# Order of splits and sums in the projections of an RWKV-7 step: weight slabs one and two ahead of the squares of x

**Profile.** How to read it: one execution, slowest core, us unless ns; L and a number is a source line. 1 busy time by engine, 2 the same in 40 slices (tenths; PEclk the granted TensorE clock), 3 DMA queues, 4 the chain that set the end, 5 groups by cost and what they waited for, 6 DMA issues and landing times. The chain is left out here.

```text
span 1555.4 us, 34020 instructions; the slowest of 8 cores (1537.6 to 1555.4 us)
## 1 busy us (share of the span) xinstructions
PE 1341.4 (86%) x14149; PEld 1216.3 (78%) x14149; DVE 1008.4 (65%) x1986; ACT 670.6 (43%) x1268; POOL 406.7 (26%) x313
## 2 busy tenths in 40 slices
PE   5979999999868888888888888888786779899996
PEld 5979999998857677777676777777675659799996
DVE  4656545569447777777778787777766337577742
ACT  4211110123336566566656565666435214454531
POOL 1100000047513434333434343324253420200001
PEclk8979999999978999999999999999998759899998
DMA  5721221245320000000000000010100047255650
GB/s 166 217 73 60 82 68 51 71 127 175 121 87 2 23 24 24 24 24 24 4 22 24 24 24 24 24 35 2 39 8 1 8 140 222 82 203 176 209 171 29
DMA packets 81447, 113.33 MB, mean 73 GB/s; under 512 B 13520, under 2 KB 64976, under 8 KB 81296
## 3 DMA queue, kind: packets, MB, share of 16 engines
q1 hardware_dynamic: 81296, 111.16, 23.6%
HBM read 92.53 MB, written 18.61 MB: 71 GB/s over the span
## 5 line engine op out<-in xcount | busy, mean ns | idle before, releaser
L1133 DVE TENSOR_TENSOR b_x<-b_pB,f_space 128x512 f16<-128x512 f32 (+1 forms) x246 | 158.0, 672 | 63.3 <-PE b_pB L1495 62.6
L63 PE MATMUL a_pp<-a_xh,a_wh 128*128 128x280 f32 (+1 forms) x512 | 164.2, 321 | 11.0 <-DVE a_raw L454 5.3
L65 PE MATMUL a_pp<-a_xh,a_wl 128*128 128x280 f32 (+1 forms) x512 | 161.3, 315 | 0.0
L64 PE MATMUL a_pp<-a_xl,a_wh 128*128 128x280 f32 (+1 forms) x512 | 161.2, 315 | 0.0
L1755 DVE TENSOR_TENSOR c_wl<-k_masked,c_wh 128x1024 fp32r<-128x1024 f32 (+1 forms) x76 | 99.2, 1308 | 43.7 <-ACT c_wh L1712 41.7
L1495 PE MATMUL b_pB<-b_t,b_ph 128*128 128x128 f16 (+1 forms) x984 | 94.8, 219 | 35.3 <-DVE b_x L1133 10.1
L1712 ACT ACTIVATE c_wh<-k_masked 128x1024 fp32r<-128x1024 f32 (+1 forms) x76 | 85.5, 1128 | 81.4 <-PE c_pb L65 30.0
L63 PE MATMUL a_pp<-f_xh,a_wh 128*128 128x384 f32 (+1 forms) x312 | 103.4, 331 | 11.8 <-DVE a_wl L228 11.3
L1495 PEld LDWEIGHTS b_pB<-b_t,b_ph 128*128 128x128 f16 (+1 forms) x984 | 59.4, 97 | 66.1 <-ACT b_t L967 28.4
L63 PEld LDWEIGHTS a_pp<-a_xh,a_wh 128*128 128x128 f32 x512 | 98.9, 193 | 14.2 <-DVE a_xl L405 5.0
L463 DVE SCALAR_TENSOR_TENSOR a_out<-a_dif,a_mu,a_raw 128x384 f32<-128x384 f32 (+2 forms) x85 | 80.7, 950 | 45.1 <-DMA s_fm<-a_out 36.9
(11 more groups left out here) (324 smaller groups left out, 3958.0 us busy)
## 6 DMA issues: line engine op xcount, KB each, us to landing
k_masked<-in_w_ffn_in SPq DMA_DIRECT2D x44, 512.0 KB, 3.8
a_wraw<-in_w_in SPq DMA_DIRECT2D x38, 512.0 KB, 4.7
f_space<-s_fm SPq DMA_DIRECT2D x14, 832.0 KB, 5.1
k_masked<-in_w_ffn_out SPq DMA_DIRECT2D x16, 704.0 KB, 5.3
s_fm<-a_out SPq DMA_DIRECT2D x52, 192.0 KB, 2.0
f_space<-in_xT SPq DMA_DIRECT2D x16, 384.0 KB, 8.1
s_fm<-a_out SPq DMA_DIRECT2D x33, 128.0 KB, 1.8
k_masked<-in_w_branch SPq DMA_DIRECT2D x8, 512.0 KB, 6.3
```

Source lines behind the costliest of these rows:

```text
L63: pe.matmul(out, lhs[0], rhs[0], start=first, stop=False)
L64: pe.matmul(out, lhs[0], rhs[1], start=False, stop=False)
L65: return pe.matmul(out, lhs[1], rhs[0], start=False, stop=last)
L1133: dve.tensor_tensor(x16[0:n, hs, 0:n], bank(pB, g % 2, n), lb, ALU.mult).then_inc(S["xm"], 1)
```

**Timings so far.**

- median of three runs: 1555.55 us
- the profiled execution's own time: 1557.37 us
- its span, slowest core (core 0): 1555.4 us
- spans of the cores: 1537.6 to 1555.4 us
- TensorE matmul busy: 1341.4 us, 86%
- VectorE, ScalarE, GpSimd busy: 1008.4, 670.6, 406.7 us
- core 0, 20 to 30 us: PE busy 6.02 of 10.00 us, granted clock 0.53
- core 0, 30 to 80 us: PE busy 9.53 us or more in each 10.00 us, granted clock 0.96 or more
- core 0, 80 to 100 us: PE busy 12.29 of 20.00 us, granted clock 0.64
- core 0, 100 to 320 us: PE busy 217.41 of 220.00 us
- one job of 24 matmuls, full clock: 4.16 us (same matmul of two jobs: 57.88 and 62.04)

**Computes.**

```python
def _rmsnorm(x, g):
    xf = x.astype(jnp.float32)
    y = xf * lax.rsqrt(jnp.mean(xf * xf, axis=-1, keepdims=True) + RMS_EPS)
    return (y * g.astype(jnp.float32)).astype(x.dtype)
...
def _block(x, shift_prev, wkv_prev, pool_prev, start_pos, v_first, vres, lw):
    ...
    xn = _rmsnorm(x, g_mix_pre)
    proj = jnp.einsum('btd,de->bte', xn, w_in)
    ps = proj[..., :D_SHIFT]
    ps_prev = jnp.concatenate([shift_prev[:, None, :].astype(ps.dtype), ps[:, :-1]], axis=1)
    mixed = (ps + (ps_prev - ps) * mu_shift).astype(f32)
    ...
```

**Modification.** On ScalarE the high parts of slabs one and two are written ahead of the squares of group zero, and `keep_row(0)` comes after slab seven rather than slab four. On VectorE the low parts of slabs one and two come ahead of the fold of group zero, and that of slab three ahead of the mean square. On VectorE also the low parts of x of group one are made behind slabs 7 to 10 of group zero, two parts behind each, where they were behind slabs 9 to 12. On TensorE the sums come behind slab two in group zero and slab one in the others (they were behind slab zero), and the spread behind slab four in group zero and slab three in the others (it was behind slab one).

```diff
             hi_x(0, (0, 1))
             hi_w(act, 0)
             hi_x(0, range(2, KB))
+            hi_w(act, 1)
+            hi_w(act, 2)
             squares(0)
-            for i in range(1, NST):
+            for i in range(3, NST):
                 hi_w(act, i)
-                if i == 4:
+                if i == 7:
                     keep_row(0)
...
-            fold(0)
             lo_w(dve, 1, wl_done)
             lo_w(dve, 2, wl_done)
+            fold(0)
+            lo_w(dve, 3, wl_done)
             mean_square(0)
-            lo_w(dve, 3, wl_done)
             dve.wait_ge(cons, landed(2))
             dve.wait_ge(ones_set, done(5))
             diagonal(0)
...
-                    for k in ((2 * i - 18, 2 * i - 17) if g == 0 else (i - 3,)):
+                    for k in ((2 * i - 14, 2 * i - 13) if g == 0 else (i - 3,)):
                         if 0 <= k < KB and i < NST:
                             lo_x(g + 1, k)
...
                 mm.then_inc(proj_done, 1)
-                if i == 0:
+                if i == (1 if g else 2):
                     sums(g)
-                if i == 1:
+                if i == (3 if g else 4):
                     spread(g)
```

**After the run.** About level: a run takes 0.39% less time than it did.

The change makes the kernel faster, by half of what was forecast: 1549.65 us median against 1556.17 us of the kernel before (20 runs of each), a ratio of 0.9961 (95% interval 0.9951 to 0.9971). Medians are of all executions; ratios, intervals and mean spans leave out the executions in which the cores of a die were slow at a lower clock. The profiled execution took 1551.42 us; its slowest core is core 3 with a span of 1549.5 us.

A forecast was written before the change was run, and what follows sets the result against it. It took TensorE as held twice in the first 100 us by square, fold, sums: 10.5 us earlier in group one, sums costing 1.5 back, fold waits giving 1, together 10; plus 2.5 for stores: 12.5 less, 1543 us, range 1536.5 to 1549.

The forecast's parts named there:

- the stores, for whose earlier landing it counted 2.5: Weights are asked for earlier, so stores may land earlier and win up to 6 us more; 2.5 us counted.
- Slab one starts near 20 us, 6.5 us earlier: Group zero on TensorE: splitting slabs one and two first lets slab one start near 20 instead of 26.56 us.
- Up to 0.5 us is lost for a late slab four: Group zero on TensorE: a late slab four takes up to 0.5 us off the about 6.5 us won at slab one.
- VectorE's timing behind 60 us is unchanged: VectorE's evacuations start some 5 us later but wait for stores, as at 60.37; its timing after that stays unchanged.
- it isn't kept by itself: The about 6.5 us won ahead of slab one in group zero is not kept; VectorE's last x split then decides.
- The x split two slabs earlier is worth 3.8 us: VectorE's last x split of group one ends about 3.8 us earlier, at 85.3 instead of 89.10 us.
- The later groups' fold waits are worth about 1 us: At the later groups' starts, some 1 us of TensorE's waits for the fold goes, all together.
- The way to the other side: Late x loads and evacuations slip VectorE's x splits 10 us or more, TensorE lacks buffers at slab six: about 1557; slower 0.03.

**Why the prediction was right in its direction and wrong in its size.**

The forecast was 1543 us (12.5 us less), range 1536.5 to 1549. Measured were 1549.65 us against 1556.17, a ratio of 0.9961 (0.9951 to 0.9971), 6.5 us less. The main cause of the shortfall is one collision in the new order of group zero. GpSimd's split of slabs five and seven now begins in the same microsecond as VectorE's diagonal, and two of the three diagonal writes took 2.25 and 2.39 us instead of 0.28, on every core. The first row, for which all evacuations wait, is kept at 43.4 us instead of 32.2 (mean of the cores); 5.2 of these 11.2 us come of the collision. With one wait added that makes GpSimd start behind the diagonal, the writes took 0.28 us each, and the kernel took 1543.83 us, a ratio to before of 0.9929 (0.9904 to 0.9955); the mean span of the cores fell from 1539.9 to 1535.8 us.

That this is the forecast's time is luck in part, as its terms were not met there either: the later groups brought 6.7 us where it had 1, the last group gave 3.1 us back, and the stores, for whose earlier landing it counted 2.5, let VectorE go on at 57.3 us against 57.7 before.

The other 6 us by which the row is late cost VectorE nothing visible. In the kernel before, VectorE's first evacuations ran into GpSimd's splits instead: a step of 0.62 us took 2.58 and a split of 1.22 us took 3.42. With GpSimd started right behind the diagonal those splits lie in VectorE's idle time, and VectorE gets past its long wait for a store at 57.3 us, although its row came 6 us later.

- **Slab one starts near 20 us, 6.5 us earlier: about right.** It was at 26.56 us on core 0 and is at 19.18 there; in the mean of the cores it is 5.7 us earlier (24.9 and 19.3). No idle time stands ahead of slabs two and three.
- **Up to 0.5 us is lost for a late slab four: wrong.** TensorE waits 3.2 us there, on all eight cores, and on seven of them it then runs a part of slab four at half clock (on core 3 most of it): its matmuls start 0.32 us apart instead of 0.17. The forecast names no cost for the diagonal, whose three writes took 0.68 us before, and never asked what GpSimd would do at that moment. In the kernel before, GpSimd's splits had to wait until 35.2 us (core 0) for the row to be kept, and the diagonal was done by 29.8. The change takes that order away, since ScalarE now makes slabs five to seven ahead of the row.
- **VectorE's timing behind 60 us is unchanged: wrong, and this is the step that failed.** VectorE's long wait for a store ended at 63.2 us instead of 57.7 (mean of the cores), and slab ten's low part and the x split came late with it. The collision makes this delay: with GpSimd held behind the diagonal the wait ended at 57.3, and the squares of group one started at 81.3 us, earlier than the forecast has them. The low part of slab six stands behind the first evacuation, the load of slab ten behind slab six, and the stores that VectorE waits for behind those loads in the queue. In the changed kernel TensorE waits 3.6 to 5.1 us for slab ten, and the squares of group one start at 87.1 us, where the forecast's shift of 3.8 from 86.6 gives 82.8. With group zero in the old order and the rest of the change kept they start at 81.6. That kernel took 1548.49 us, ratio 0.9943 (0.9921 to 0.9965), and ended the projections 7.3 us ahead of the changed one (its mean span is 5.4 us shorter). Holding GpSimd back does not take the wait for slab ten away: 3.7 us of it stay in the mean, and in the old order of group zero there is none. So even without the collision the time won ahead of slab one is lost again at slab ten, as the forecast said of it that it isn't kept by itself.
- **The x split two slabs earlier is worth 3.8 us: right.** Alone it starts the squares 4.4 us earlier (82.2) and took 1552.18 us against 1556.37 of the kernel before on the same chip, ratio 0.9961 (0.9934 to 0.9988). The changed kernel without it starts the squares 4.0 us later and has a ratio of 0.9989 (0.9967 to 1.0012).
- **The later groups' fold waits are worth about 1 us: too small.** From the row of group one to the row of the last group it takes 202.5 us instead of 211.4, of which the two rows' new places explain 2.2 (two slabs of group one are 8.3 us, two of the last group 6.1); so 6.7 us. The four waits for the fold on core 0 before add up to 2.6 us (0.45, 0.53, 1.04 and 0.57), and behind three of them TensorE ran at half clock for a while. The two timelines below show one start, before and after (TensorE, third row of the first: the first matmuls behind the sums).

```profile
213.74 1.50 PE L527 MATMUL f_pD<-a_ones,f_space 128*128 128x1 f32 x12 [0.53 <-DVE f_space L413]
215.10 0.63 PE L63 MATMUL a_pp<-a_xh,a_wh 128*128 128x384 f32 x1
215.52 0.53 PE L64 MATMUL a_pp<-a_xl,a_wh 128*128 128x384 f32 x1
215.84 0.53 PE L65 MATMUL a_pp<-a_xh,a_wl 128*128 128x384 f32 x1
```

```profile
209.88 1.39 PE L529 MATMUL f_pD<-a_ones,f_space 128*128 128x1 f32 x12
```

  With the sums one slab later the fold is long done, there is no wait, and the granted clock of core 0 over the 20 us around this start is 1.00, where it was 0.91.
- **Nothing was forecast for the last group, and 4.4 us are given back there.** TensorE is 11.1 us ahead at the last row and 6.7 at the end of the projections. VectorE starts on the last group only 5.0 us earlier, as its row also comes two slabs later. Between 300 and 430 us TensorE waits 6.9 us for evacuations, before the change 3.8 (mean of the cores). The windows of core 3 below show the stretch (the busy time of each engine in 20 us, TensorE first, VectorE third), before and then after: VectorE is busy for 18.4 and 19.3 of 20 us, and TensorE less than before.

```profile
340.00:360.00 20.00, 18.21 (x132) 18.02 (x131) 13.74 (x28) 5.30 (x5) 11.95 (x5) 0.95 0.63 173
360.00:380.00 20.00, 19.43 (x147) 19.23 (x146) 18.63 (x42) 5.78 (x6) 12.84 (x6) 0.96 0.70 215
```

```profile
340.00:360.00 20.00, 15.54 (x95) 15.07 (x96) 18.38 (x36) 6.37 (x6) 14.22 (x6) 0.83 0.55 156
360.00:380.00 20.00, 18.54 (x143) 18.14 (x143) 19.27 (x42) 6.37 (x6) 13.16 (x7) 1.00 0.67 201
```

  Putting the last group's sums and spread back to their old places was expected to save 3 to 4 us and saved 1.0 in the stages (ratio 0.9954, 0.9932 to 0.9975, against 0.9961). The waits for evacuations fell to 3.9 us and 4.6 us were saved behind the row; 3.6 were lost ahead of it, where the wait for the fold (1.32 us on core 0) and matmuls at half clock came back.
- **The way to the other side**, a late row that makes the x splits late by 10 us or more, was in part what happened: the x splits were late by 4.3 us against the forecast (87.1 and 82.8), and TensorE stood ahead of slabs four and ten for want of low parts of weights. Ahead of slab six, where the forecast had it run out of buffers, no core waits as much as 0.3 us.

The Trainium skill has the rule for the collision, in "SBUF — State Buffer", section "Who interferes with whom": a VectorE instruction in a 2-port mode, or one with two SBUF inputs against a GpSimd instruction that reads SBUF, shares a pair of ports with GpSimd, and the one that comes second is blocked until the first is done. The trace agrees: each of the two blocked writes lasted about one split of GpSimd (2.25 and 2.39 us; the two splits took 4.71 us together), and with the splits behind the diagonal both took 0.28 us. There GpSimd began 0.2 us behind a split of VectorE, and its own two splits took 5.67 us. No run shows in which mode the diagonal was written.

Two of the kernels (group zero in the old order, and GpSimd held back) are 14 us ahead of the kernel before at the end of the projections, and 9 to 11 us by their ratios. The rest of the kernel doesn't take the difference: from the end of the projections to the end of the span all seven profiled executions need 1106 to 1110 us (mean of the cores). The profiled execution of the kernel before is rather a long one, with a mean span of 1548.8 us where its executions have 1545.3; that of the changed kernel too (1543.3 and 1539.9), and those of the two faster kernels are not. So the stages overstate the distance by some 3.5 us; where these lie stays open. What would take the wait ahead of slab ten away in the new order stays open as well. Whether the new order of group zero would be worth anything with a row that comes earlier was not tried; with the collision taken out it is level with the old order.

**What to carry to other kernels.**

Filling an engine's idle time at the start is worth nothing by itself if the work that is pushed back is what the next engine waits for: follow the pushed work (here the row, then the evacuations, then weights and stores) to the place where it is next missed (here slab ten). When a wait between engines is taken away or moved, list what will now run at the same time, GpSimd against VectorE above all, and look at the short instructions that may be caught. A short wait ahead of TensorE costs more than its length when the clock falls with it (here four waits of 2.6 us in all, and 6.7 us gone with them), so a reduction that waits is better put one job later, where its input is long done.

**What the runs showed of the hardware that was not expected.**

- GpSimd subtractions of 128x1024 floats, 4.71 us for two, blocked VectorE's writes of 128x128 floats for their whole length: 2.25 and 2.39 us instead of 0.28. Two blocked writes held VectorE for 4.1 us and moved the mean span of the cores by 4.1 us (the end of the projections by 7.5 us in the profiled executions). A blocked instruction shows as a long one and not as idle time ahead of it, so no view of waits lists it; the shortest and the longest duration of one line (0.28 and 2.39 us) do.
- Behind a wait of 0.53 us and 1.50 us of sums with one column each TensorE went from 0.17 us per matmul to 0.32 us, that is to 1.2 GHz, for some ten matmuls. Behind the same sums without a wait ahead of them it stayed at full clock (granted 1.00).
